# All sixteen token gathers run ahead of the first expert's weights, over five PSUM banks instead of six

## The chip, the cores and the metric

The kernel runs on one core of a Trainium2 chip. The metric is the device time of one execution in microseconds (us), as the median of several runs. A core has five engines that run their own instruction streams and meet only at semaphores: TensorE (PE, matrix products; its weight loads are listed as PEld), VectorE (DVE), ScalarE (ACT), GpSimd (POOL) and SyncE (SP), whose queue issues most of the DMA transfers here. TensorE writes into eight PSUM banks, `bank[0]` to `bank[7]`, of 512 f32 columns each; DVE and ACT read them.

## The reference, cut to what matters

```python
def moe(h, router, wg, wu, wd):                   # the last block of the second (last) layer
    logits = (h @ router).astype(jnp.float32)
    top_v, top_i = lax.top_k(logits, TOP_K)       # 2 of 8 experts for each token
    gates = jax.nn.softmax(top_v, axis=-1)
    combine = jnp.sum(jax.nn.one_hot(top_i, N_EXPERTS) * gates[..., None], axis=-2)
    y = jnp.zeros_like(h)
    for e in range(N_EXPERTS):
        y = y + combine[..., e:e + 1] * swiglu(h, wg[e], wu[e], wd[e])
    return y
```

`swiglu(h, wg, wu, wd)` is `(silu(h @ wg) * (h @ wu)) @ wd`. There are 264 tokens (256 of a prompt, 8 samples), the model width is 1024, an expert's hidden width is 1408. Everything is f32. Ahead of this block lie a mixer and a dense feed-forward in layer 0 and a mixer in layer 1; behind it only a last normalization.

## The kernel before

Each f32 operand is split in two `fp32r` parts, a rounded one ("hi") and the rest ("lo"), and each product is taken as hi\*hi + hi\*lo + lo\*hi, so a weight tile costs a DMA load into a `raw` buffer, a copy on ACT (`w_hi`), a subtraction on DVE (`w_lo`), and three groups of matmuls.

**The mixture.** The router's choice gives every token a slot in each of its two experts, 128 slots an expert. `token_hot` is the one-hot matrix of tokens by slots; DVE writes it in `mark_slots`, first for experts 0 and 1, then for experts 2 to 7. The tokens lie in three tiles of 88 rows. A product of the normalized tokens `h_hi`, `h_lo` with `token_hot` gathers the tokens of an expert into its slots: `gather(n)` on PE does this for two experts (`n // 4`) and two of the eight 128-wide slices of the model width (`n % 4`), in 12 matmuls of 88 rows and 256 columns into one bank. ACT then rounds the bank into `packed` (`round_packed(n)`), DVE subtracts to get the lo half (`rest_of_packed(n)`, which raises the semaphore `packed_lo`), and the bank is free. Gathers 0 to 3 make expert 0 and 1 complete; there are sixteen.

**Expert units.** An expert's work is cut in units, one per weight tile: 8 of the gate projection, 8 of the up projection (128 by 1408 each), 11 of the down projection (128 by 1024). `unit_e` on PE runs 9 matmuls for a gate or up unit, with the packed tokens stationary and the weights moving, in pieces of 512, 512 and 384 columns: gate into banks 0 to 2, up into banks 3 to 5, down into 6 and 7. `split_e` on ACT and on DVE makes `w_hi` and `w_lo` of a unit in a ring of four; ACT waits until the unit four places back is used on PE. The first 16 units (gate and up of expert 0, the "head") have a ring of only four raw buffers, because the other five buffers of the mixture's raw ring, `raw_e`, lie over `h_hi`, `h_lo` and `token_hot`. SP loads head unit j when DVE is done with unit j - 4 (`moe_lo`). Behind the head come seven turns of 27 units (gate of the next expert, down of this one, up of the next), and SP may load the first five units of turn 0 only when all gathers are done:

```python
                elif turn == 0 and j < RAW_RING - RING:
                    sp.wait_ge(packed_lo, 16)
                    sp.wait_ge(tail_out, 64)
                    sp.wait_ge(final_out, 32)
```

**The order in the head before.** It is written out by hand on each engine. PE: gathers 0 to 3, a wait for `packed_lo` of 4, unit 0, 24 small matmuls that give each slot its gate (line 1588), the transposes of `token_hot` for one expert (`turn_hot(j)`, into bank 3 or 4, units 0 to 7), then gather 4 + j, unit j + 1, and so on: gather 15 follows unit 11. Ahead of unit 8 PE waits until ACT has copied the last of the eight transposes out of its bank (`hot_copied`). ACT and DVE follow the same order: at each step a split three units ahead, the copy of the transposes to `slot_hot` (ACT), then the rounding of a gather. Gathers 0 to 3 use banks 0 to 3, the later ones banks 6 and 7 in turn.

Of the kernel before, what the change touches and what calls it, by code (L numbers as in the profile page):

```python
# [9 lines left out]
T = SEQ + DEC  # L10
# [8 lines left out]
N_EXPERTS = 8  # L19
D_FF_E = 1408  # L20
FE = D_FF_E // 128
# [41 lines left out]
HEAD_UNITS = 2 * KT  # L63
TURN_UNITS = 2 * KT + FE
LOAD_AHEAD = 3


def build_program(nc, a, o):
# [4 lines left out]
    ACT = mybir.ActivationFunctionType  # L73
# [4 lines left out]
    with ctx:  # L78
# [50 lines left out]
        def at(name, shape, offset, dt=f32):  # L129
            size = 4  # L130
            for n in shape[1:]:
                size *= n
            assert arena_base + offset + size <= arena_end, (name, arena_base + offset + size - arena_end)
            return nc.alloc_sbuf_tensor_at("at_" + name, shape, dt, offset=arena_base + offset)
# [43 lines left out]
        slot_hot = at("slot_hot", [128, N_EXPERTS, T], 65536, f32r)  # L178
# [26 lines left out]
        bank = [ctx.enter_context(nc.psum_tensor(f"bank{i}", [128, 512], f32)) for i in range(8)]  # L205
# [74 lines left out]
            return s + RING if layer == 0 and it == 1 else s  # L280

        def gather_bank(n):
            return n if n < 4 else 6 + n % 2

        def raw_slot(j, turn):

            return j % RING if turn is None else (j + RING) % RAW_RING
# [206 lines left out]
        def _(act):  # L494
# [220 lines left out]
            def split_e(j, kts_cols, turn=None):  # L715
                u = j if turn is None else HEAD_UNITS + TURN_UNITS * turn + j
                wait_raw(act, j, turn)
                if turn is None and j < SPLIT_RING:
                    act.wait_ge(unit_used, LAST_UNIT)
                else:  # L720
                    act.wait_ge(moe_used, u - SPLIT_RING + 1)
                act.activation(w_hi[u % SPLIT_RING][:, 0:kts_cols, :], raw_e[raw_slot(j, turn)][:, 0:kts_cols, :], ACT.Copy).then_inc(moe_hi, 1)  # L722

            def round_packed(n):

                q, d = n // 4, n % 4
                act.wait_ge(gathered, n + 1)
                act.activation(packed[:, 2 * q:2 * q + 2, 0, 256 * d:256 * (d + 1)].rearrange("p e (d s) -> p e d s", d=2),
                               bank[gather_bank(n)][:, :].rearrange("p (d e s) -> p e d s", d=2, e=2), ACT.Copy).then_inc(packed_hi, 1)
# [14 lines left out]
            def silu_gate(e, u):  # L744

                act.wait_ge(moe_used, u)
                if e:
                    act.wait_ge(hid_turned, 3 * e)
                for p, (c0, width) in enumerate(PIECES):
                    act.activation(act_e[:, c0:c0 + width], bank[p][:, 0:width], ACT.Silu).then_inc(gate_silu, 1)  # L750
# [9 lines left out]
                    act.activation(packed[:, ds(e, 1), 0, 512 * c:512 * (c + 1)].rearrange("p a n -> p (a n)"), bank[6 + c][:, :], ACT.Copy,  # L760
                                   scale=slot_gate[:, ds(e, 1)]).then_inc(y_hi_done, 1)

            for n in range(4):
                round_packed(n)
            for j in range(2, HEAD_UNITS + LOAD_AHEAD):
                if j < HEAD_UNITS:
                    split_e(j, FE)
                else:
                    split_e(j - HEAD_UNITS, FE, turn=0)
                at = j - LOAD_AHEAD  # L770
                if 0 <= at < N_EXPERTS:
                    act.wait_ge(hot_turned, at + 1)
                    act.activation(slot_hot[:, at, :], bank[3 + (at + 1) % 2][:, 0:T], ACT.Copy).then_inc(hot_copied, 1)
                if 0 <= at < 12:
                    round_packed(4 + at)
                if at == KT:
                    silu_gate(0, KT)
            act.wait_ge(y_lo_done, 1)
# [48 lines left out]
        def _(dve):  # L827
# [244 lines left out]
            def split_e(j, kts_cols, turn=None):  # L1072
                u = j if turn is None else HEAD_UNITS + TURN_UNITS * turn + j
                dve.wait_ge(moe_hi, u + 1)
                hi, lo = w_hi[u % SPLIT_RING][:, 0:kts_cols, :], w_lo[u % SPLIT_RING][:, 0:kts_cols, :]
                dve.tensor_tensor(lo, raw_e[raw_slot(j, turn)][:, 0:kts_cols, :], hi.bitcast(f32), ALU.subtract).then_inc(moe_lo, 1)  # L1076
# [9 lines left out]
            def rest_of_packed(n):  # L1086
                q, d = n // 4, n % 4
                dve.wait_ge(packed_hi, n + 1)
                view = [packed[:, 2 * q:2 * q + 2, half, 256 * d:256 * (d + 1)].rearrange("p e (d s) -> p e d s", d=2) for half in range(2)]
                dve.tensor_tensor(view[1], bank[gather_bank(n)][:, :].rearrange("p (d e s) -> p e d s", d=2, e=2), view[0].bitcast(f32), ALU.subtract).then_inc(packed_lo, 1)  # L1090
# [72 lines left out]
            step_of(dve.scalar_tensor_tensor(over[0:ROWS, :, :], slot[0:ROWS, :, :], float(CAP), gates[0:ROWS, :, :], ALU.is_ge, ALU.mult))  # L1163
            assert steps[0] == ROUTED, steps[0]
            dve.wait_ge(unit_used, LAST_UNIT)
            for n in range(4):
                rest_of_packed(n)
            split_e(1, FE)

            def gate_up(e, u):  # L1170

# [14 lines left out]
                    hi, lo = (packed[:, ds(e, 1), half, 512 * c:512 * (c + 1)].rearrange("p a n -> p (a n)") for half in range(2))  # L1186
                    dve.scalar_tensor_tensor(lo, bank[6 + c][:, :], slot_gate[:, ds(e, 1)], hi.bitcast(f32), ALU.mult, ALU.subtract).then_inc(y_lo_done, 1)

            for j in range(2, HEAD_UNITS + LOAD_AHEAD):
                if j < HEAD_UNITS:  # L1190
                    split_e(j, FE)
                else:
                    split_e(j - HEAD_UNITS, FE, turn=0)
                if j == 3:
                    dve.wait_ge(gate_slots, 1)
                    dve.tensor_reduce(slot_gate[:, :], bank[5][:, 0:2 * N_EXPERTS].rearrange("p (e s) -> p e s", s=2), AX.X, ALU.add).then_inc(y_lo_done, 1)
                if 0 <= j - LOAD_AHEAD < 12:
                    rest_of_packed(4 + j - LOAD_AHEAD)

            def turn_e(e, last):  # L1200
                for j in range(TURN_UNITS):
# [24 lines left out]
            with dve.If(n_rows > CAP):  # L1226
# [3 lines left out]
                with dve.Fori(0, N_EXPERTS) as e:  # L1230
# [3 lines left out]
                    with dve.Fori(0, FE) as f:  # L1234
                        n = e * FE + f
# [24 lines left out]
        def _(pe):  # L1260
# [267 lines left out]
            def gather(n):  # L1528

                q, d = n // 4, n % 4  # L1530
                if n >= 6:
                    pe.wait_ge(packed_lo, n - 1)
                for dd in range(2):
                    kt = 2 * d + dd
                    for m in range(6):
                        i, part = m // 2, (h_hi, h_lo)[m % 2]
                        rows = TOKEN_TILES[i][1]
                        mm = pe.matmul(bank[gather_bank(n)][:, 256 * dd:256 * (dd + 1)], part[0:rows, i, 128 * kt:128 * (kt + 1)],  # L1538
                                       token_hot[0:rows, i, 2 * q:2 * q + 2, :].rearrange("p e s -> p (e s)"), start=(m == 0), stop=(m == 5))
                mm.then_inc(gathered, 1)  # L1540
# [7 lines left out]
            pe.wait_ge(hot, 3)  # L1548
            pe.wait_ge(h_lo_done, 6)
            for n in range(4):  # L1550
                gather(n)

            def unit_e(kind, k, j, e, turn=None):
                u = j if turn is None else HEAD_UNITS + TURN_UNITS * turn + j
                pe.wait_ge(moe_lo, u + 1)
                hi, lo = (t[u % SPLIT_RING][:, :, :].rearrange("p a b -> p (a b)") for t in (w_hi, w_lo))
                if kind == "down":
                    s_hi, s_lo, last, first_bank, pieces = hid_hi[:, k, :], hid_lo[:, k, :], FE - 1, 6, ((0, 512), (512, 512))
                else:
                    s_hi, s_lo = (packed[:, e, half, CAP * k:CAP * (k + 1)] for half in range(2))  # L1560
                    last, first_bank, pieces = KT - 1, 0 if kind == "gate" else 3, PIECES
                for n, (s, w) in enumerate(((s_hi, hi), (s_hi, lo), (s_lo, hi))):
                    for p, (c0, width) in enumerate(pieces):
                        mm = pe.matmul(bank[first_bank + p][:, 0:width], s, w[:, c0:c0 + width], start=(k == 0 and n == 0),  # L1564
                                       stop=(k == last and n == 2))
                mm.then_inc(moe_used, 1)
# [7 lines left out]
                    mm.then_inc(hid_turned, 1)  # L1574


            pe.wait_ge(packed_lo, 4)
            for j in range(HEAD_UNITS):
                if j == KT:
                    pe.wait_ge(hot_copied, N_EXPERTS)  # L1580
                    pe.wait_ge(y_lo_done, 1)
                unit_e(("gate", "up")[j // KT], j % KT, j, 0)
                if j == 0:
                    pe.wait_ge(hot, 6)
                    pe.wait_ge(route, HALVED)
                    for e in range(N_EXPERTS):
                        for i, (_, rows) in enumerate(TOKEN_TILES):
                            mm = pe.matmul(bank[5][:, 2 * e:2 * e + 2], token_hot[0:rows, i, e, :], gate_parts[0:rows, i, e, :], start=(i == 0), stop=(i == 2))
                    mm.then_inc(gate_slots, 1)
                if j < N_EXPERTS:  # L1590
                    turn_hot(j)
                if j < 12:
                    gather(4 + j)

            def turn_e(e):
                for j, (kind, ahead, k) in enumerate(TURN):
# [41 lines left out]
            with pe.If(n_rows > CAP):  # L1638
                pe.wait_ge(moe_added, KT)
                pe.wait_ge(all_added, KT)  # L1640
                with pe.Fori(0, N_EXPERTS) as e:
# [4 lines left out]
                    with pe.Fori(0, FE) as f:  # L1646
                        n = e * FE + f
# [115 lines left out]
```

## Time and profile before

| what | value |
|---|---|
| median of 3 runs | 967.29 us (965.72 to 968.5) |
| the profiled execution, its own time | 971.12 us |
| its span in the trace | 969.3 us |
| PE, DVE, ACT busy | 919.9, 693.7, 576.3 us |
| granted TensorE clock, mean over the span | 0.957 |

The profile is of one execution. Its span is the time from the first to the last instruction in the trace. The granted clock is 1.00 at 2.4 GHz and 0.50 at 1.2 GHz; a stretch with both shows a mean. Times within the trace are us from the span's start.

### The profile page before, as it was taken

What the parts mean: (1) busy time and instruction counts of PE and PEld (TensorE: products, weight loads), DVE (VectorE), ACT (ScalarE), POOL (GpSimd) and SP (SyncE); (2) the same over time, 40 slices, a digit from 0 to 9 for tenths busy, and PEclk for the clock granted to TensorE, in tenths of its full rate; (3) what the DMA queues carried; (4) which work ended last, traced back from release to release, by engine and by line L of the source; (5) the groups of instructions that cost most, each with busy time, mean ns of one, the idle gap of its engine ahead of it and who ended that gap; (6) DMA issues with size and microseconds to landing.
All of it is one profiled execution on the core that took longest, in us unless ns stands there. A gap on an engine that the chain in (4) does not pass through costs nothing.

```text
span 969.3 us, 15299 instructions
## 1 busy us (share of the span) xinstructions
PE 919.9 (95%) x5904; PEld 845.5 (87%) x5904; DVE 693.7 (72%) x805; ACT 576.3 (59%) x715; POOL 166.6 (17%) x142
## 2 busy tenths in 40 slices
PE   6989999999999999799978998999999999999996
PEld 6979899999999999798958997888888888888886
DVE  5799374766665547974545558989898989898953
ACT  6654476555453456444542567878787878787752
POOL 4173066222211112730630000000000000000000
PEclk9999799999999999987985999999999999999997
DMA  8833035655695445320342449989898989899901
GB/s 301 292 118 110 1 110 215 210 175 183 206 313 185 151 129 175 109 87 1 120 174 90 149 157 414 415 322 406 316 408 314 416 316 416 309 416 320 382 13 45
DMA packets 51788, 217.82 MB, mean 225 GB/s; under 512 B 6110, under 2 KB 6238, under 8 KB 51332
## 3 DMA queue, kind: packets, MB, share of 16 engines
q1 hardware_dynamic: 50692, 210.15, 59.6%
q0 software_dynamic: 608, 5.27, 1.5%
q10 hardware_dynamic: 432, 1.64, 0.4%
q8 instruction: 37, 0.61, 0.2%
q14 instruction: 19, 0.16, 0.0%
HBM read 210.06 MB, written 7.43 MB: 224 GB/s over the span
## 4 chain that ended last, share of the span: by engine, by line
PE 80%; DVE 4%; DMA 4%; ACT 4%; issue 3%; POOL 3%; SPq 1%; DVEq 0%; POOLq 0%; ACTq 0%
PE bank L1564 37%; PE bank L1286 9%; PE bank L1287 8%; PE bank L1288 8%; PE bank L1538 3%; PE bank L1315 2%; PE bank L1434 2%; PE bank L1356 2%; DMA sb_raw<-in_in_units_dram 2%; PE bank L1613 2%; ACT sb_w_hi L503 1%; DMA h_saved<-at_scaled_m 1%; POOL at_state L472 1%; PE bank L1573 1%; DVE at_sided L950 1%
## 5 line engine op out<-in xcount | busy, mean ns | idle before, releaser
L858 DVE TENSOR_TENSOR sb_w_lo<-sb_raw,sb_w_hi 128x1024 fp32r<-128x1024 f32 (+1 forms) x116 | 168.6, 1454 | 73.1 <-ACT sb_w_hi L503 70.8
L1286 PE MATMUL bank<-at_act_hi,sb_w_hi 128*128 128x264 f32 x672 | 193.6, 288 | 12.5 <-DVE sb_w_lo L858 9.7
L503 ACT ACTIVATE sb_w_hi<-sb_raw 128x1024 fp32r<-128x1024 f32 (+1 forms) x116 | 127.0, 1100 | 127.4 <-PE bank L1288 110.7
L1564 PE MATMUL bank<-sb_w_hi,at_packed 128*128 128x512 f32 (+1 forms) x768 | 193.9, 382 | 3.9 <-DVE sb_w_lo L1076 2.5
L1287 PE MATMUL bank<-at_act_lo,sb_w_hi 128*128 128x264 f32 x672 | 191.1, 284 | 0.0
L1288 PE MATMUL bank<-at_act_hi,sb_w_lo 128*128 128x264 f32 x672 | 191.1, 284 | 0.0
L1076 DVE TENSOR_TENSOR sb_w_lo<-at_raw_e,sb_w_hi 128x1408 fp32r<-128x1408 f32 (+1 forms) x112 | 159.2, 1447 | 30.2 <-ACT sb_w_hi L722 30.0
L1564 PEld LDWEIGHTS bank<-sb_w_hi,at_packed 128*128 128x128 f32 x768 | 141.8, 191 | 28.4 <-DVE sb_w_lo L1076 2.3
L722 ACT ACTIVATE sb_w_hi<-at_raw_e 128x1408 fp32r<-128x1408 f32 (+1 forms) x112 | 139.4, 1244 | 43.9 <-PE bank L1564 37.2
L1076 DVE TENSOR_TENSOR sb_w_lo<-sb_raw,sb_w_hi 128x1408 fp32r<-128x1408 f32 (+1 forms) x104 | 149.7, 1470 | 21.2 <-ACT sb_w_hi L722 20.5
L722 ACT ACTIVATE sb_w_hi<-sb_raw 128x1408 fp32r<-128x1408 f32 (+1 forms) x104 | 130.5, 1262 | 37.6 <-PE bank L1564 35.9
L1286 PEld LDWEIGHTS bank<-at_act_hi,sb_w_hi 128*128 128x128 f32 x672 | 127.4, 190 | 13.2 <-DVE sb_w_lo L858 10.0
L1287 PEld LDWEIGHTS bank<-at_act_lo,sb_w_hi 128*128 128x128 f32 x672 | 127.6, 190 | 0.1
L1288 PEld LDWEIGHTS bank<-at_act_hi,sb_w_lo 128*128 128x128 f32 x672 | 126.8, 189 | 0.0
L1564 PE MATMUL bank<-sb_w_lo,at_packed 128*128 128x512 f32 (+1 forms) x384 | 104.2, 380 | 0.0
L1564 PEld LDWEIGHTS bank<-sb_w_lo,at_packed 128*128 128x128 f32 x384 | 71.6, 191 | 12.0
L1564 PE MATMUL bank<-sb_w_hi,at_hid_hi 128*128 128x512 f32 x176 | 55.6, 397 | 0.6 <-DVE at_hid_lo L1181 0.6
L1564 PE MATMUL bank<-sb_w_hi,at_hid_lo 128*128 128x512 f32 x176 | 55.5, 396 | 0.0
L1564 PE MATMUL bank<-sb_w_lo,at_hid_hi 128*128 128x512 f32 x176 | 55.5, 396 | 0.0
L1286 PE MATMUL bank<-at_ffn_hi,sb_w_hi 128*128 128x264 f32 x176 | 50.1, 284 | 0.0
L1288 PE MATMUL bank<-at_ffn_hi,sb_w_lo 128*128 128x264 f32 x176 | 50.0, 284 | 0.0
L1287 PE MATMUL bank<-at_ffn_lo,sb_w_hi 128*128 128x264 f32 x176 | 49.9, 284 | 0.0
(254 smaller groups left out, 1421.8 us busy)
## 6 DMA issues: line engine op xcount, KB each, us to landing
sb_raw<-in_moe_w_up_dram SPq DMA_DIRECT2D x36, 704.0 KB, 7.2
at_raw_e<-in_moe_w_down_dram SPq DMA_DIRECT2D x49, 512.0 KB, 6.5
at_raw_e<-in_moe_w_gate_dram SPq DMA_DIRECT2D x35, 704.0 KB, 8.9
sb_raw<-in_up_units_dram SPq DMA_DIRECT2D x44, 512.0 KB, 3.4
sb_raw<-in_moe_w_gate_dram SPq DMA_DIRECT2D x29, 704.0 KB, 8.6
sb_raw<-in_in_units_dram SPq DMA_DIRECT2D x39, 512.0 KB, 4.0
sb_raw<-in_moe_w_down_dram SPq DMA_DIRECT2D x39, 512.0 KB, 4.8
at_raw_e<-in_moe_w_up_dram SPq DMA_DIRECT2D x28, 704.0 KB, 6.1
```

The lines of the kernel that those rows point to most:

```text
L503: act.activation(w_hi[s][:, 0:kts, :], raw[s][:, 0:kts, :], ACT.Copy).then_inc(hi_done, 1)
L722: act.activation(w_hi[u % SPLIT_RING][:, 0:kts_cols, :], raw_e[raw_slot(j, turn)][:, 0:kts_cols, :], ACT.Copy).then_inc(moe_hi, 1)
L858: dve.tensor_tensor(w_lo[s][:, 0:kts, :], raw[s][:, 0:kts, :], w_hi[s][:, 0:kts, :].bitcast(f32), ALU.subtract).then_inc(lo_done, 1)
L1076: dve.tensor_tensor(lo, raw_e[raw_slot(j, turn)][:, 0:kts_cols, :], hi.bitcast(f32), ALU.subtract).then_inc(moe_lo, 1)
L1286: pe.matmul(out[:, 0:T], w_hi[s][:, k, :], hi[:, c, :], start=(c == 0), stop=False)
L1287: pe.matmul(out[:, 0:T], w_hi[s][:, k, :], lo[:, c, :], start=False, stop=False)
L1288: mm = pe.matmul(out[:, 0:T], w_lo[s][:, k, :], hi[:, c, :], start=False, stop=(c == halves * kts - 1))
L1315: mm = pe.matmul(bank[4 + i % 4][:, 128 * h:128 * (h + 1)], left(h), right(h), start=True, stop=True)
L1356: mm = pe.matmul(bank[2][:, c:c + 1], state[:, b, h, :], q[:, h, SEQ + b:SEQ + b + 1], start=True, stop=True)
L1434: mm = pe.matmul(bank[s][:, 0:T], w[s][:, k, :], x[:, k, :], start=(k == HEADS and n == 0), stop=(k == HEADS - 1 and n == 2))
L1538: mm = pe.matmul(bank[gather_bank(n)][:, 256 * dd:256 * (dd + 1)], part[0:rows, i, 128 * kt:128 * (kt + 1)], token_hot[0:rows, i, 2 * q:2 ...
L1564: mm = pe.matmul(bank[first_bank + p][:, 0:width], s, w[:, c0:c0 + width], start=(k == 0 and n == 0), stop=(k == last and n == 2))
```

## The change

PE runs all sixteen gathers in a row ahead of unit 0; gathers 4 to 15 no longer follow units 0 to 11. They go round the five banks 0, 1, 2, 3, 6, and gather n waits for the fifth gather back to be read out (`packed_lo` of n - 4). The wait for the whole of `token_hot` (`hot` of 6) stands ahead of gather 4 instead of behind unit 0. Unit 0 waits for `packed_lo` of 16 instead of 4. ACT and DVE round all sixteen in a row as well, with the splits of units 2 and 3 in between, behind the fifth and the ninth; DVE's split of unit 1 stands ahead of the first rounding instead of behind the fourth. In the loop over the remaining splits, which begins at unit 4 instead of 2, ACT copies the transposes of experts 0 and 1 at one step, and DVE's reduction of the slot gates moves from step 3 to step 4.

```diff
         def gather_bank(n):
-            return n if n < 4 else 6 + n % 2
+            return (0, 1, 2, 3, 6)[n % 5]
...
-            for n in range(4):
+            for n in range(16):
                 round_packed(n)
-            for j in range(2, HEAD_UNITS + LOAD_AHEAD):
+                if n in (4, 8):
+                    split_e(1 + n // 4, FE)
+            for j in range(4, HEAD_UNITS + LOAD_AHEAD):
                 if j < HEAD_UNITS:
                     split_e(j, FE)
                 else:
                     split_e(j - HEAD_UNITS, FE, turn=0)
                 at = j - LOAD_AHEAD
-                if 0 <= at < N_EXPERTS:
-                    act.wait_ge(hot_turned, at + 1)
-                    act.activation(slot_hot[:, at, :], bank[3 + (at + 1) % 2][:, 0:T], ACT.Copy).then_inc(hot_copied, 1)
-                if 0 <= at < 12:
-                    round_packed(4 + at)
+                for e in (0, 1) if at == 1 else (at,):
+                    if e < N_EXPERTS:
+                        act.wait_ge(hot_turned, e + 1)
+                        act.activation(slot_hot[:, e, :], bank[3 + (e + 1) % 2][:, 0:T], ACT.Copy).then_inc(hot_copied, 1)
                 if at == KT:
                     silu_gate(0, KT)
...
             dve.wait_ge(unit_used, LAST_UNIT)
-            for n in range(4):
+            split_e(1, FE)
+            for n in range(16):
                 rest_of_packed(n)
-            split_e(1, FE)
+                if n in (4, 8):
+                    split_e(1 + n // 4, FE)
...
-            for j in range(2, HEAD_UNITS + LOAD_AHEAD):
+            for j in range(4, HEAD_UNITS + LOAD_AHEAD):
                 if j < HEAD_UNITS:
                     split_e(j, FE)
                 else:
                     split_e(j - HEAD_UNITS, FE, turn=0)
-                if j == 3:
+                if j == 4:
                     dve.wait_ge(gate_slots, 1)
...
-                if 0 <= j - LOAD_AHEAD < 12:
-                    rest_of_packed(4 + j - LOAD_AHEAD)
...
-                if n >= 6:
-                    pe.wait_ge(packed_lo, n - 1)
+                if n >= 5:
+                    pe.wait_ge(packed_lo, n - 4)
...
             pe.wait_ge(hot, 3)
             pe.wait_ge(h_lo_done, 6)
             for n in range(4):
+                gather(n)
+            pe.wait_ge(hot, 6)
+            for n in range(4, 16):
                 gather(n)
...
-            pe.wait_ge(packed_lo, 4)
+            pe.wait_ge(packed_lo, 16)
             for j in range(HEAD_UNITS):
...
                 if j == 0:
-                    pe.wait_ge(hot, 6)
                     pe.wait_ge(route, HALVED)
...
                 if j < N_EXPERTS:
                     turn_hot(j)
-                if j < 12:
-                    gather(4 + j)
```

## Rows read from the trace of the kernel before

**Rows 1.** The page: busy time of each engine.
```profile
PE 919.9 (95%) x5904; PEld 845.5 (87%) x5904; DVE 693.7 (72%) x805; ACT 576.3 (59%) x715; POOL 166.6 (17%) x142
```
**Rows 2.** The chain that ended last, in order of time: start, us, what.
```profile
510.16 10.60 PE bank L1538 x48
522.15 3.89 PE bank L1564 x9
526.04 4.91 PE bank L1588 x24
530.95 0.56 PE bank L1546 x3
531.51 2.63 PE bank L1538 x12
534.14 3.52 PE bank L1564 x9
...
538.09 1.47 PE bank L1538 x12
539.56 1.92 PE bank L1564 x9
...
573.23 1.46 PE bank L1538 x12
...
576.97 7.87 DMA at_raw_e<-in_moe_w_gate_dram
```
**Rows 3.** SP's waits from 460 to 640 us: in total, times, longest.
```profile
SPq L359 <- DVE at_packed L1090: 10.8, 1, 10.8
```
**Rows 4.** PE's waits from 509 to 596 us: in total, times, longest.
```profile
PE bank L1564 <- DVE sb_w_lo L1076: 2.5, 3, 0.9
PE bank L1564 <- DVE at_packed L1090: 1.4, 1, 1.4
```
**Rows 5.** PE's waits from 595 to 935 us: in total, times, longest.
```profile
PE bank L1564 <- DVE at_hid_lo L1181: 0.6, 1, 0.6
```
**Rows 6.** Windows: length, engines' busy times (instructions), PEclk, DMA share, GB/s.
```profile
510.20:520.70 10.50, 10.50 (x48) 10.24 (x48) 6.04 (x17) 1.79 (x3) 0.00 (x0) 0.50 0.01 2
522.20:537.40 15.20, 15.20 (x57) 14.00 (x58) 6.69 (x6) 3.96 (x5) 0.00 (x0) 0.50 0.43 143
538.00:574.50 36.50, 36.50 (x241) 33.68 (x241) 22.10 (x20) 24.02 (x31) 0.00 (x0) 1.00 0.47 158
```
**Rows 7.** ACT's timeline: gather roundings, a split, and the copy of the last transposes.
```profile
515.66 0.60 ACT L728 ACTIVATE at_packed<-bank 128x512 fp32r<-128x512 f32 x1 [1.91 <-PE bank L1538]
...
520.78 0.60 ACT L728 ACTIVATE at_packed<-bank 128x512 fp32r<-128x512 f32 x1 [1.96 <-PE bank L1538]
...
558.15 1.37 ACT L722 ACTIVATE sb_w_hi<-sb_raw 128x1408 fp32r<-128x1408 f32 x1
559.80 0.39 ACT L773 ACTIVATE at_slot_hot<-bank 128x264 fp32r<-128x264 f32 x1 [0.28 <-PE bank L1546]
```
**Rows 8.** DVE's timeline: the rest of a gather, and a split.
```profile
534.80 0.69 DVE L1090 TENSOR_TENSOR at_packed<-bank,at_packed 128x512 fp32r<-128x512 f32 x1 [3.64 <-ACT at_packed L728]
536.07 1.63 DVE L1076 TENSOR_TENSOR sb_w_lo<-sb_raw,sb_w_hi 128x1408 fp32r<-128x1408 f32 x1 [0.58 <-ACT sb_w_hi L722]
```
**Rows 9.** DMA issues from 530 to 575 us: count, KB each, us to landing.
```profile
sb_raw<-in_moe_w_up_dram SPq DMA_DIRECT2D x8, 704.0 KB, 4.0
```
**Rows 10.** The chain in order of time, two products of layer 0's mixer.
```profile
92.24 1.76 PE bank L1356 x16
94.00 3.31 PE bank L1315 x16
...
104.44 3.20 PE bank L1356 x16
```
**Rows 11.** Windows in that mixer, columns as in Rows 6.
```profile
96.00:98.00 2.00, 2.00 (x14) 2.00 (x12) 1.92 (x7) 0.67 (x3) 0.00 (x0) 0.59 0.00 0
98.00:100.00 2.00, 2.00 (x19) 2.00 (x19) 0.00 (x0) 0.35 (x2) 1.58 (x2) 1.00 0.00 0
```
## The prediction, made before the changed kernel ran

> **What bounds the kernel now.** I read the page first: PE is busy for 919.9 of 969.3 us and no other engine comes near [rows 1]. So a time is saved only where PE stands idle or runs at the low clock. Then I read the chain of waits through the head of the mixture. It names PE throughout, but for one DMA piece of 7.87 us in front of turn 0 [rows 2]. The list of SP's waits says where that comes from: SP stood 10.8 us in one wait for the last gather's rest before it could load turn 0 [rows 3]. This looks like what the change is aimed at. But PE's own waits say what it costs: three waits for a split behind that load, 2.5 us together, and one of 1.4 us ahead of unit 0, for gathers 0 to 3 to be rounded [rows 4]. While SP waits, PE still has units 12 to 15 to do. Behind the head PE waits 0.6 us in 340 us [rows 5], so what the head takes longer or shorter appears one for one at the end.
>
> The last view is the granted clock in windows. From 510.2 to 520.7 us PE runs the 48 matmuls of gathers 0 to 3 without a gap, and the clock is 0.50 (1.2 GHz) throughout; it is still 0.50 to 537.4 us, and 1.00 (2.4 GHz) from 538.0 on [rows 6]. The reader is to see two things. A gather at the low clock takes 2.63 us, at the high clock 1.47 (1.45 where no transposes stand in front) [rows 2]. And the gathers themselves did not raise the clock: 10.5 us of them on end left it low. What stood ahead of the rise was unit 1, 9 matmuls of 128 rows and up to 512 columns, 3.52 us of it [rows 2]. In layer 0's mixer the same is seen: 16 products with all 128 rows, 3.31 us on end at the low clock [rows 10], and the clock is 0.59 in the mean from 96 to 98 us and 1.00 behind [rows 11]. A gather has 88 rows.
>
> **The change part by part.**
>
> Gathers 4 to 15. Before, one of them (gather 4) ran at the low clock, 2.63 us, and eleven at the high one: seven behind transposes at 1.47 and four at 1.45 or 1.46, the last at 573.23 us [rows 2], in all 2.63 + 10.29 + 5.81 = 18.7 us. After the change they follow gathers 0 to 3 directly, so they begin in the state in which these ran. If a gather does not raise the clock, all twelve run at the spacing of the first ones: ACT's roundings of gathers 1 and 3 start 5.12 us apart, 2.56 us each [rows 7]. 12 x 2.56 = 30.7 us. **Plus 12.0 us.** The bounds are the two clocks: 30.7 us and 12 x 1.46 = 17.5 us. I take the low clock, because 48 matmuls of just this shape are the nearest row there is.
>
> The Trainium skill, "TensorE: Matmul & The Clock Gate", Part 1, has throttled as the default and says that sustained matmul activity releases the throttle. By that the clock would rise during the front gathers; the row of 10.5 us at 0.50 [rows 6] does not agree with it for this shape. What the time would be if it did rise is the first rival below, priced from rows.
>
> Banks and the splits in between. A gather waits for the fifth back. ACT spends 0.60 us on a rounding and 1.37 on a split [rows 7], DVE 0.69 and 1.63 [rows 8]; even with a split in a step that is 1.97 and 2.32 us against 2.56. Nothing is late; at the high clock four spare banks take up DVE's excess of some 0.9 us, twice. Zero. DVE's split of unit 1 stands ahead of the first rest now, 1.63 us; that rest is first wanted by gather 5, some 12 us after gather 0 begins. Zero.
>
> The 1.4 us ahead of unit 0 [rows 4] stay: they now stand behind gather 15. Zero.
>
> The load of turn 0. With all gathers done, SP issues it right behind head load 15, about when unit 7 is done, so eight units ahead of its use, 15 us at 1.92 us each [rows 2]. The three waits go: **minus 2.5 us**; bounds 0 (another split is late in their place) and 2.5.
>
> Unit 8. PE waits there for ACT's copy of the last transposes, 0.39 us [rows 7]. Before, gather 11 stood between and hid it. Now nothing does: **plus 0.45 us** with the hops; up to 1.0 if ACT is behind with its split.
>
> The cover for the weight feed. Without gathers between them units follow at 1.92 us instead of 3.4. A raw buffer goes round in a load of 4.0 us [rows 9], 1.37 on ACT, 1.63 on DVE and some 0.3 of hops and issue, 7.3 us for four units, while PE takes 4 x 1.92 = 7.7. It just fits: zero. If two loads at a time slow each other, say to 5 us, it is 8.3 against 7.7, 0.15 us a unit over a dozen, up to 2 us.
>
> Where the clock rises. Unit 0 at the low clock (3.89 us), the gate matmuls (4.91) and the transposes (0.56) [rows 2] stay low as before: they follow low gathers in both kernels. Before, it rose at the end of unit 1. After, units 1, 2 and 3 follow with only transposes between; I expect it at the end of unit 1 or within unit 2, so between 0 and 2.2 us more (a unit at half the clock is twice 1.92 us). **Plus 1.0 us**; up to 3.8 should it rise only in unit 3.
>
> Sum: 12.0 - 2.5 + 0.45 + 1.0 = +11.0 us. On the profiled execution's own 971.12 us that is 982.1. That execution stands 3.8 us over the median of the runs, 967.29; I put the difference on the median: **978.3 us**. Its own range, from the bounds of the terms: 12.0 - 2.5 + 0.4 + 0 = +9.9 up to 12.0 + 0 + 1.0 + 3.8 = +16.8, and 3 us below for where before's runs had the clock rise (they spread by 2.8 us): 974 to 984.
>
> **The rivals.**
>
> The clock rises during the front gathers (the other side, faster). Each gather of the twelve run low adds 2.56 - 1.46 = 1.1 us. If it rises right behind gather 3: 17.5 - 18.7 = -1.2; unit 0 takes 1.92 instead of 3.89, -2.0; the 24 gate matmuls gain as the one-column products of the mixer do, 1.76 against 3.20 us for 16 [rows 10], so 4.91 becomes 2.7, -2.2; transposes -0.3; unit 1 -1.6; then -2.5 and +0.45 as above. Together -9.3 us: 958. It comes out level when eight or nine of the twelve ran low, and slower behind that. For it: nothing shows that a longer run of gathers would not do it. Against it: 10.5 us without a gap did not, and the extra gathers are the same in shape and operands.
>
> The weight feed becomes the bound (slower still). If loads slow each other so far that the round of a buffer goes to 10 us, a unit takes 2.5 us and a dozen units add 7 us: 985. For it: the cover above is only 0.4 us in 7.7. Against: DMA was at a share of 0.47 in the stretch with a unit every 3.4 us [rows 6]; at one every 1.92 us that is some 0.83, not over.
>
> The DMA piece is worth what the chain says (no change). If the 7.87 us and the splits behind it had really been idle time of PE, some 12 us would come back and eat the loss: 967. Against: PE's waits there are 2.5 us [rows 4].
>
> **How the numbers follow.** The forecast has 0.78; the clock rising in the gathers 0.15, of which 0.12 early enough to be faster, 0.02 level and 0.01 slower; the feed as bound 0.06; the full chain's worth 0.01. About 0.3% (2.9 us) is what a measurement of this kernel can tell. So slower 0.85, same 0.03, faster 0.12. The range for 8 in 10 is the forecast's own, with a margin towards the other cases: 970 to 985. The faster case, near 958, is left out.
>
> **What would show it.** In the changed kernel's windows the clock should stand at 0.50 from the first gather to some 55 us later, and the 192 matmuls of line 1538 take 41 us in one stretch; unit 0 starts near 553 us instead of 522; PE's waits for a split ahead of turn 0 are gone, and a wait of about half a microsecond stands at unit 8; SP's wait for `at_packed` is gone. If the gathers' mean spacing falls to 1.5 us part of the way through, the first rival holds and the forecast is wrong. If PE waits for `sb_w_lo` through units 4 to 15, the feed is the bound.

## The result, and the profile after

The changed kernel took 980.77 us (median of 4, 980.31 to 981.79) beside 967.19 us for the kernel before: 13.6 us slower, a ratio of 1.0143 (95% interval 1.0117 to 1.0169). The forecast was slower by 11.0 us, 978.3 us, between 970 and 985. Ratios here leave out executions more than 1.5% above the fastest of their kernel; where that hides something, the single times are given. A second set of executions, below, gave 979.22 against 968.25 us, 11.0 us.

The chain of the changed kernel through the head, in order of time (start, us, what):

```profile
508.17 41.31 PE bank L1539 x192
...
550.88 3.89 PE bank L1568 x9
554.77 4.91 PE bank L1591 x24
559.68 0.56 PE bank L1547 x3
560.24 3.42 PE bank L1568 x9
...
563.90 1.95 PE bank L1568 x9
...
577.10 0.40 ACT at_slot_hot L776
...
577.54 23.53 PE bank L1568 x108
601.08 1.20 PE bank L1577 x11
```

This answers to [rows 2]. All sixteen gathers are now one piece, 192 matmuls in 41.31 us, 2.58 us a gather; unit 0 begins at 550.88 us instead of 522.15. The DMA piece in front of turn 0 is gone from the chain. Its windows (columns as in [rows 6]) say why the piece is so long:

```profile
508.20:549.40 41.20, 41.20 (x192) 40.97 (x192) 18.86 (x32) 11.48 (x17) 0.00 (x0) 0.50 0.17 53
550.90:562.50 11.60, 11.60 (x43) 10.63 (x44) 1.80 (x2) 1.77 (x2) 0.00 (x0) 0.50 0.19 64
566.00:602.00 36.00, 35.52 (x179) 30.40 (x179) 29.45 (x21) 28.38 (x28) 0.00 (x0) 1.00 0.92 344
```

PE is busy for the whole of 41.2 us and the granted clock is 0.50 from one end to the other. It rises only in unit 1. PE's waits from 505 to 620 us, and SP's from 460 to 640 (in total, times, longest), answer to [rows 4] and [rows 3]; the first line is the wait ahead of gather 0:

```profile
PE bank L1539 <- DVE at_h_lo L1084: 3.4, 1, 3.4
PE bank L1568 <- DVE at_packed L1091: 1.4, 1, 1.4
PE bank L1568 <- ACT at_slot_hot L776: 0.5, 1, 0.5
```

```profile
SPq L359 <- DVE sb_w_lo L1077: 146.4, 44, 22.5
SPq L359 <- DVE sb_w_lo L859: 48.8, 4, 39.4
```

The three waits of PE for a split and SP's wait for the last gather are gone, so the change does what it seems to be for. By PE's own waits that is worth 2.5 us. The wait ahead of unit 0 has stayed at 1.4 us, and the new one at unit 8 is there, 0.5 us.

### The profile page after: what moved, and what is told of

Its sections match the earlier page's. It is cut to its first block, busy times and chain, and to the rows that moved or that the text cites. A ratio compares the mean times of both kernels' runs of the same rounds, so it can differ in the third digit from the quotient of the medians.

```text
span 978.7 us, 15298 instructions
## 1 busy us (share of the span) xinstructions
PE 934.2 (95%) x5904; PEld 860.8 (88%) x5904; DVE 695.7 (71%) x805; ACT 576.7 (59%) x715; POOL 167.9 (17%) x142
## 4 chain that ended last, share of the span: by engine, by line
PE 83%; DVE 5%; ACT 3%; POOL 3%; issue 3%; DMA 3%; SPq 0%; DVEq 0%; POOLq 0%; ACTq 0%
PE bank L1568 38%; PE bank L1287 9%; PE bank L1288 8%; PE bank L1289 8%; PE bank L1539 4%; PE bank L1316 2%; PE bank L1435 2%; PE bank L1357 2%; PE bank L1614 2%; DMA sb_raw<-in_in_units_dram 1%; DMA h_saved<-at_scaled_m 1%; ACT sb_w_hi L503 1%; POOL at_state L472 1%; PE bank L1577 1%; DVE at_sided L951 1%
## 5 line engine op out<-in xcount | busy, mean ns | idle before, releaser
L1568 PEld LDWEIGHTS bank<-sb_w_lo,at_packed 128*128 128x128 f32 x384 | 71.6, 191 | 12.0
```

## The experiments

**Both kernels once more.** The profiled execution of before was 3.9 us above the median of its other runs, and the first difference of medians was 2.6 us over the forecast one.

> The kernel before, unchanged, for a second trace of it. The profiled execution of before took 971.12 us, 3.9 us above the median of its other runs, and the predicted difference was 11.0 us where the medians differ by 13.6. Theory: the place where the clock rises in the head differs from execution to execution of the kernel before (behind unit 1 in the first trace), so this trace, if it is one near 967 us, shows the clock at 1.00 earlier, within unit 0 or the 24 gate matmuls, worth some 3 to 6 us. Rival: the head is the same to 0.3 us, from gather 0 to the first turn, and the 3.9 us lie elsewhere in the kernel.

Measured: 967.56 us (median of 10). The profiled execution took 965.70 us, 5.4 us less than the first one. Its chain:

```profile
506.85 10.60 PE bank L1538 x48
...
530.83 3.37 PE bank L1564 x9
...
589.61 1.20 PE bank L1573 x11
590.81 9.36 PE bank L1564 x43
```

My theory fell. The clock rose in unit 1 again, and from gather 0 to the end of the transposes ahead of turn 0's down units the head took 590.81 - 506.85 = 84.0 us (84.4 in the first trace). The difference lies outside: gather 0 began 3.3 us earlier, and from the last scatter (the last product of the mixture) to the end of the span it was 15.3 us instead of 17.0. These are stretches in which the clock is low for a while: from 428 to 450 us, in layer 1's mixer, its mean was 0.53 in the first trace and 0.77 in the second. That this is the cause is not shown: in the second trace of the changed kernel, below, the same window has 0.77 too, and gather 0 begins later, at 508.50 us.

> The changed kernel, unchanged, in more executions. From gather 0 to the last transpose in front of turn 0's down units the two traces of before take 84.4 and 84.0 us and the one of the changed kernel 94.1, so the head costs about 10 us; the first four executions gave 13.6. Theory: the rest is chance, since executions of one kernel differ by several us in the low-clock stretches of the mixers ahead of the head and of the last normalization behind it; with more executions the difference of the medians falls to 9 to 12 us (976 to 979 us against some 967). Rival: the changed kernel is slower by 3 to 4 us outside the head too, and the median stays at 980 or more.

Measured: 979.22 us (median of 6, 976.56 to 980.55) beside 968.25 us for before (median of 29, 958.52 to 972.91): 11.0 us by the medians, and 13.0 by the ratio, 1.0134 (1.0097 to 1.0171, so 9.4 to 16.6 us). The chain:

```profile
508.50 41.31 PE bank L1539 x192
...
560.57 3.03 PE bank L1568 x9
...
600.96 1.20 PE bank L1577 x11
602.16 10.07 PE bank L1568 x46
```

The head took 93.7 us (94.1 in the first trace of the changed kernel), so 9.7 us more than before in either pair of traces. From its end to the end of the last scatter all four traces take 357.8 us. What separates single executions and the medians, 9.4 to 13.6 us, from 9.7 therefore lies ahead of gather 0 and behind the last scatter (17.0 and 15.3 us before, 18.6 and 16.9 after), where both kernels do the same work. The rival, 3 to 4 us of loss outside the head, is left with these two stretches; the interval does not exclude 2 us or more there.

**The clock raised ahead of the gathers.** Extra matmuls on a weight tile, whose results nobody reads, go into the three waits of PE for the router's chain:

```diff
+            def fill(b, count, rows=128, width=512):
+                for i in range(count):
+                    flat = w_hi[0][0:rows, :, :].rearrange("p a b -> p (a b)")
+                    pe.matmul(bank[b][:, 0:width], w_hi[0][0:rows, i % 8, :], flat[:, 128 * (i % 7):128 * (i % 7) + width], start=True, stop=True)
...
+                    pe.wait_ge(moe_lo, 1)
+                    fill(5, 8)
                     pe.wait_ge(logits_scaled, 1)
...
+                    fill(7, 10)
                     for ii, (_, r) in enumerate(TOKEN_TILES):
...
+            fill(5, 16)
             pe.wait_ge(hot, 3)
             pe.wait_ge(h_lo_done, 6)
```

> The changed kernel with 34 extra matmuls whose results nothing reads: 128 rows and 512 columns of expert 0's first weight tile, 8, 10 and 16 of them in the three stretches in which TensorE waits for the router's chain ahead of gather 0. Nothing of the computation is left out. Theory (the loss is the low clock in the twelve gathers moved to the front, and gathers hold a high clock although they do not raise it): the granted clock is 1.00 at gather 0 and stays there; the sixteen gathers take 23.4 us instead of 41.3, unit 0, the gate matmuls and unit 1 some 6 us less; with up to 3 us lost where the extra matmuls overrun the waits, 957 to 960 us, below both kernels. Rival a (the front position itself costs: the rounding on ACT and DVE or the weight feed takes over at the high clock): the gathers stay at 2.0 us or more each at a clock of 1.00, or waits for w_lo appear in the units, and the time stays above 967. Rival b (gathers let the clock fall again): it is 0.50 again before gather 8, and the time is 970 to 978.

Measured: six executions in two groups, 957.86, 958.55 and 958.64, and 977.47, 978.69 and 981.87 us. The trace is of the second group. PE's timeline ahead of gather 0, and windows there:

```profile
501.25 3.92 PE L1505 MATMUL bank<-sb_w_hi 128*128 128x512 f32 x16
508.29 0.55 PE L1547 MATMUL bank<-at_token_hot,at_h_hi 88*128 88x256 f32 x1 [3.12 <-DVE at_h_lo L1084]
```

```profile
506.00:507.00 1.00, 0.00 (x0) 0.00 (x0) 1.00 (x4) 0.00 (x0) 0.00 (x0) 1.00 0.00 0
507.00:508.00 1.00, 0.00 (x0) 0.00 (x0) 1.00 (x2) 0.00 (x0) 0.00 (x0) 0.70 0.00 0
508.00:509.00 1.00, 0.71 (x3) 0.74 (x4) 1.00 (x3) 0.00 (x0) 0.00 (x0) 0.50 0.00 0
508.30:549.50 41.20, 41.20 (x192) 40.99 (x192) 18.89 (x32) 11.48 (x17) 0.00 (x0) 0.50 0.16 53
```

The extra matmuls ended 3.1 us before gather 0 could start. The clock was still 1.00 in the first part of that idle time, fell in the second, and sixteen gathers then ran at 0.50 and took as long as ever. The other three executions have the time that the theory gave for gathers at the high clock, but there is no trace of them; the next run was to show it.

> after_fill with 30 instead of 16 extra matmuls in the last of the three stretches, 6.4 us at the high clock instead of 3.5, so that TensorE no longer stands idle for 3 us ahead of gather 0. Theory (gathers hold a high clock and do not raise a low one; the shorter fill let the clock fall in that idle time in about half of its executions): all executions are near 958 us, 955 to 961, none near 980, and the sixteen gathers take 23.1 us. Rival (the clock falls within the gathers, by chance): some executions are again near 980.

Measured: 960.55 us (median of 10, 956.39 to 963.93), a ratio of 0.9934 (0.9905 to 0.9964) to the kernel before. No execution is near 980; four of the ten lie above the 961 expected, by 3 us at most. The chain, and the window of the gathers:

```profile
510.33 23.05 PE bank L1547 x192
...
585.43 1.20 PE bank L1586 x11
586.63 25.58 PE bank L1577 x113
```

```profile
510.40:533.30 22.90, 22.90 (x192) 22.76 (x190) 17.01 (x30) 11.27 (x17) 0.00 (x0) 1.00 0.29 95
```

The same 192 matmuls in the same place take 23.05 us, 1.44 each gather, where they took 41.31. So neither the rounding on ACT and DVE nor the five banks paced them at 2.58 us; the clock did. Behind the gathers it fell again: unit 0 took 3.31 us and the gate matmuls 4.91.

**What the change is worth without the clock.** The kernel before with the same extra matmuls, short and long:

> The kernel before with the same 34 extra matmuls; nothing of the computation is left out. Theory: the clock is 1.00 from gather 0 on; gathers 0 to 4 gain 5.9 us, unit 0 2.0, the gate matmuls 2.2, unit 1 1.6, so some 12 us less: 954 to 958 us. At the high clock the two orders then differ only by the waits ahead of turn 0 (2.5 us in favour of the change) and the wait at unit 8 (0.5 us against it): after_fill should be 0 to 3 us faster than this one. Rival a: this one is faster than after_fill by 5 us or more, because the front position itself costs. Rival b (the clock falls in the gathers): this one gains its 12 us or most of it, after_fill does not.

> The kernel before with the longer fill. Beside after_fill_long it shows what the change is worth where the clock is high in both. Theory: only the waits ahead of turn 0 (2.5 us) and at unit 8 (0.5 us) are left of the change, so this one is 956 to 961 us and the changed one 0 to 3 us faster. Rival (the front position costs by itself): this one is faster by 5 us or more.

Measured: 959.98 us with the short fill (median of 5; ratio 0.9926, 0.9895 to 0.9956) and 959.34 us with the long one (median of 10; ratio 0.9924, 0.9894 to 0.9954). The chain with the long one:

```profile
511.46 5.77 PE bank L1546 x48
...
587.66 1.20 PE bank L1582 x11
588.86 23.18 PE bank L1573 x102
```

From gather 0 to the end of those transposes it is 77.4 us, against 76.3 in the changed order (586.63 - 510.33). With the clock high in the front gathers of both, the change is 1.1 us faster in the traces, and by the medians, 960.55 and 959.34, the two are not told apart. That refutes the rival that the front position costs by itself, 5 us or more, and it puts what the change is worth without the clock, with SP's wait of 10.8 us gone, near 1 us. PE's waits for a split ahead of turn 0 are 1.5 us in this trace, not 2.5. The gain of the short fill was expected at 12 us; by the medians, 966.26 us for the kernel before beside it and 959.98, it is 6.3. In its trace, of the fastest of the five executions, the head took 72.9 us, some 11 less than without the fill, although the clock fell again in gather 4, right behind the gate matmuls (0.64 in the mean from 516 to 518 us), and unit 1 took 3.17 us. What the other four executions lost is not shown.

**Units ahead of the row.** The clock can be raised without extra work, by the order alone:

```diff
         def gather_bank(n):
-            return (0, 1, 2, 3, 6)[n % 5]
+            return n if n < 4 else (3, 4, 6, 7)[n % 4]
...
-            pe.wait_ge(hot, 6)
-            for n in range(4, 16):
-                gather(n)
...
-            pe.wait_ge(packed_lo, 16)
+            pe.wait_ge(packed_lo, 4)
             for j in range(HEAD_UNITS):
...
-                if j < N_EXPERTS:
-                    turn_hot(j)
+                if j == 2:
+                    for n in range(4, 16):
+                        gather(n)
+                if j == 3:
+                    pe.wait_ge(packed_lo, 16)
+                for e in {3: (0, 1), 4: (2, 3), 5: (4, 5), 6: (6,), 7: (7,)}.get(j, ()):
+                    turn_hot(e)
```

ACT and DVE follow the same order.

> The changed kernel with one move: TensorE runs gathers 0 to 3, units 0 to 2 with the gate matmuls, and then gathers 4 to 15 in a row (over banks 3, 4, 6 and 7, which the gate units leave free), then units 3 to 15; the transposes follow in units 3 to 7. Nothing is left out and nothing is added. Theory: units 1 and 2, 128 rows in every matmul, raise the clock as they did before, and the twelve gathers that follow run at 1.46 us, 17.5 us in all instead of 30.7; the time is 963 to 969 us, near or a little below the kernel before. Rival a (position): twelve gathers in a row cost about the same 30 us wherever they stand, since the rounding paces them; 977 to 982 us. Rival b: the clock falls in the row of gathers; 970 to 980 us.

Measured: 963.36 us (median of 10), a ratio of 0.9957 (0.9930 to 0.9985). The chain, then the windows of gathers 0 to 3, of units 0 to 2 and of the row:

```profile
519.97 3.89 PE bank L1572 x9
523.86 4.91 PE bank L1596 x24
528.77 5.66 PE bank L1572 x18
534.43 17.27 PE bank L1546 x144
```

```profile
508.00:518.50 10.50, 10.50 (x48) 10.26 (x48) 7.51 (x18) 1.79 (x3) 0.00 (x0) 0.50 0.21 70
520.00:534.40 14.40, 14.40 (x53) 12.97 (x54) 3.34 (x3) 1.73 (x2) 0.00 (x0) 0.57 0.30 100
534.50:551.70 17.20, 17.20 (x145) 17.20 (x144) 11.49 (x14) 10.04 (x14) 0.00 (x0) 1.00 0.25 86
```

Twelve gathers in a row take 17.27 us behind units 1 and 2, against 30.7 behind gathers 0 to 3. PE is busy without a gap in both rows; the banks and the places of the splits differ too, but the clock that they found is 1.00 in one and 0.50 in the other. This kernel is 0.4% faster than the kernel before and so faster than both, without added work.

> units_first with the longer fill ahead of gather 0. Theory: gathers 0 to 3 take 5.9 us instead of 10.6, unit 0 2.0 instead of 3.9 and the gate matmuls 2.7 instead of 4.9, so some 9 us less than units_first: 952 to 957 us, the fastest of all. If the gate matmuls let the clock fall, units 1 and 2 raise it again, 2 to 4 us more. Rival: no faster than after_fill_long, since both have all their gathers at the high clock.

Measured: 961.4 us (median of 10; ratio 0.9943, 0.9917 to 0.9970). Half a miss: its head took 71.4 us, 9.0 less than units_first's 80.4, as expected, but gather 0 began at 512.32 us instead of 507.98. Of these 4.3 us, 2.9 had passed before its operands were ready (DVE's last `at_h_lo` ended at 510.70 us, there at 507.83); the rest is overrun, since the clock fell to 0.50 in the router's small matmuls and the 30 extra ones took 8.43 us. It is no better than after_fill_long.

**Why gathers don't raise it.** A gather differs from a unit in its 88 rows instead of 128, in a moving operand that is nearly all zeros, and in its 256 columns instead of 512 or 384. Three kernels put 48 extra matmuls ahead of gather 0 of the changed kernel, at the low clock, and differ in these alone (`fill(5, 48, rows=88, width=256)`; the same with `rows=128`; and f32 products of 128 rows and 128 columns, `xT` with the identity).

> The changed kernel with 48 extra matmuls in the idle stretch ahead of gather 0, of 88 rows and 256 columns as in a gather, but of weight values, dense where a gather's token_hot is nearly all zeros; the clock is low there. Theory a (the 88 rows are why a gather does not raise the clock): it stays at 0.50 through the 10.2 us of them and through the gathers, about 985 us. Theory b (the zeros are why): the clock rises within them, and the sixteen gathers run in 23 us, about 961 us.

> The same with all 128 rows, still 256 columns and weight values. Both theories: the clock rises within the extra matmuls, gathers 0 to 15 take some 23 us, about 961 us. If it does not, neither rows nor zeros alone are the cause, and the 256 columns of a matmul are suspect.

> The same with 48 extra f32 products of 128 rows and 128 columns that take as long, whose moving operand is the identity matrix, so nearly all zeros. Theory a (rows): the clock rises, about 961 us. Theory b (zeros): it stays at 0.50, about 985 us.

Measured, one execution each: 981.30, 960.23 and 966.66 us. Windows over the extra matmuls and the gathers of the three kernels, in that order:

```profile
500.70:510.90 10.20, 10.20 (x49) 10.20 (x49) 8.20 (x20) 0.78 (x2) 0.00 (x0) 0.50 0.01 2
510.90:551.80 40.90, 40.90 (x193) 40.68 (x191) 13.45 (x17) 11.50 (x17) 0.00 (x0) 0.50 0.16 53
```

```profile
506.00:510.00 4.00, 4.00 (x21) 4.00 (x21) 2.10 (x5) 0.78 (x2) 0.00 (x0) 0.50 0.03 9
510.00:513.60 3.60, 3.60 (x31) 3.60 (x31) 3.50 (x9) 0.00 (x0) 0.00 (x0) 0.98 0.00 0
513.70:536.70 23.00, 23.00 (x192) 22.81 (x191) 15.67 (x25) 11.27 (x17) 0.00 (x0) 1.00 0.29 95
```

```profile
504.00:508.00 4.00, 4.00 (x21) 4.00 (x21) 2.42 (x6) 0.69 (x2) 0.00 (x0) 0.50 0.02 5
508.00:512.00 4.00, 4.00 (x37) 4.00 (x37) 3.79 (x12) 0.00 (x0) 0.00 (x0) 0.97 0.00 0
516.70:539.70 23.00, 23.00 (x193) 22.84 (x191) 13.26 (x17) 11.27 (x17) 0.00 (x0) 1.00 0.22 75
```

With 88 rows of dense values the clock stayed at 0.50 for 10.2 us and for the 41 us of gathers behind them. With 128 rows it rose while the extra matmuls ran, with dense values and with the identity alike (an f32 product is recorded as two matmuls, so that kernel has 96 of them), and the gathers behind ran at 1.00 in 23.04 us. The first two differ in the rows alone; in one execution each, the rows made the difference. The third differs in its type and columns too, and shows that a moving operand of zeros does not by itself keep the clock low. It missed the 961 expected because its 96 matmuls took 12.85 us and ended some 8.6 us after gather 0's operands were ready (3.2 in the second); from gather 0 to the end of the head both took 71.6 us. The kernel before with the short fill, 72.9 us, is their counterpart, with the clock high in unit 0 and the gate matmuls as well: here the change is worth 1.3 us.

**A last try at the best version.** A fill of 22, and the gate matmuls moved from behind unit 0 to behind unit 3:

```diff
-                if j == 0:
+                if j == 3:
                     pe.wait_ge(route, HALVED)
```

> after_fill_long with 22 instead of 30 extra matmuls ahead of gather 0, and with the 24 gate matmuls behind unit 3 instead of unit 0 (DVE's reduction of them moves from its step 4 to step 6). Nothing is left out. Theory: with the long fill gather 0 began some 2 us late, and the clock fell around unit 0, where a wait of 1.4 us and 4.9 us of two-column matmuls meet; units 0 to 2 in a row hold it. About 953 to 957 us. Rival: the 1.4 us wait alone lets it fall, and the time is that of after_fill_long, 959 to 961.

Measured: eight executions, 953.09 to 962.86 us for six and 975.29 and 975.81 for two. One of those two was traced, and there the fill was too short again: gather 0 stood 1.8 us behind the last extra matmul, began at 1.00, and the clock fell 2 us later, within the gathers:

```profile
509.70:511.60 1.90, 1.90 (x16) 1.90 (x17) 1.90 (x3) 0.19 (x1) 0.00 (x0) 0.95 0.00 0
512.00:549.50 37.50, 37.50 (x176) 37.24 (x175) 16.55 (x30) 10.89 (x17) 0.00 (x0) 0.50 0.18 58
```

The six have a median of 960.2 us, that of after_fill_long, so the 953 to 957 expected was missed. What moving the gate matmuls gives in them is left open: the fill's length changed with it. The traced execution shows it for a low clock, for there, as in the changed kernel, unit 0 found 0.50:

```profile
550.95 3.89 PE bank L1577 x9
554.84 0.44 PE bank L1555 x3
555.28 2.23 PE bank L1577 x9
...
561.88 2.58 PE bank L1600 x24
```

With unit 1 right behind unit 0 the clock was 1.00 from 556 us on, and the gate matmuls took 2.58 us instead of 4.91. From unit 0 to the end of the head that makes 47.8 us instead of 51.4 and 51.0.

## Why the prediction was right, step by step

- **Gathers 4 to 15, +12.0 us.** 41.31 - 10.60 = 30.7 us, as taken; that is +12.0. The step that decided was to price them at the low clock, because 48 gathers had not raised it. after_fill_long and units_first show the other price, 1.44 us each.
- **The load of turn 0, -2.5 us.** The waits went. The twelve units from unit 8 on cost 0.2 us more at first and 3.0 less around turn 0, -2.8 in all.
- **Unit 8, +0.45 us.** 0.5 us.
- **Where the clock rises, +1.0 us.** Too much: in unit 1, as before, 3.42 and 3.03 us of it in the two traces; -0.3 us in the first with the transposes behind it.
- **The weight feed, 0.** PE waited for no split. The cover was thinner than reckoned: loads in this stretch took 5.1 us instead of 4.0 (the median of eight), at a DMA share of 0.92 instead of some 0.83, yet the ring held. What I had at zero and wasn't is the unit itself, 1.95 to 1.97 us where it was 1.91 or 1.92 between gathers: +0.3 us for units 2 to 7. Why is not shown.
- **Sum.** 12.0 - 2.8 + 0.5 - 0.3 + 0.3 = +9.7 in the head, in both pairs of traces; +11.0 forecast. That the second set of medians differ by just 11.0 us is luck: what they hold beyond the 9.7 comes from outside the head, where single executions differ by more than that.
- **From the profiled execution to the median.** Carrying the difference over was right. The margin of 3 us, kept for executions of before in which the clock rises earlier in the head, had the wrong reason: between the two traces the head varied by 0.4 us, and the spread lies ahead of gather 0 (3.3 us) and behind the last scatter (1.6 us).

The faster rival, the clock rising within the front gathers, is what happens if a long enough row of 128-row matmuls stands right in front: its 958 us is close to the 960 us of after_fill_long and after_128. The "TensorE: Matmul & The Clock Gate" page of the Trainium skill, Part 1, says that sustained matmul activity releases the throttle. after_128, where the clock rose within 48 matmuls, agrees with it; after_88, 51 us without a gap at 0.50, does not; the measurement decides. The feed as bound did not appear. The full worth of the DMA piece, some 12 us, is refuted: with the piece gone, the units from unit 8 on took 2.8 us less.

## What to carry to other kernels

A wait that heads the chain of waits is worth only what the bound engine itself stands idle for; here SP's 10.8 us were 2.5 us of PE. Before moving matmuls to the front of a stage, read the granted clock there and what ran before it rose in the trace: work that left the clock low belongs behind work that raised it (units_first). A wait of PE ahead of such work, if it is filled, has to be filled up to its end: with a fill that ended 3.1 us too early in its trace, three of six executions were near 980 us, with the long one none of ten.

## What the runs showed of the hardware that was not expected

Matmuls of 88 rows kept PE busy for 51 us on end (10.2 us extra and 41 us of gathers) at a granted clock of 0.50 without raising it, while 48 of 128 rows raised it before they were done; at the high clock the same 88-row gathers kept 1.00 for 23 us in after_fill_long. That is not without exception: in after_gates_late the clock fell 2 us into them, with an idle stretch of 1.8 us shortly before. Nor do 128 rows raise it in every case: in the first trace of before, from 431 to 446 us in layer 1's mixer, PE ran products of 128 rows without a gap, groups of 16 with one column in turn with groups of 128 columns, and the clock was 0.50 throughout.
